# Fewer filling steps in a recurrence round, and the late weight casts spread anew

## The edit

`FILL` gives how many filling steps a round takes, by its number modulo 6; their sum over six rounds goes from ten to nine. The casts of the rounds stay at their rounds (105 of them up to round 365). Behind the rounds, one cast follows each of the query blocks 0 to 52 (before: 11 to 52), and three follow each of the tiles 0 to 11 of the last projection (before: four for each of tiles 2 to 13, until all are issued). The nine pairs in the first output projection stay. The casts are the same 224 in the same order.

```diff
-FILL = (2, 2, 1, 1, 2, 2)
+FILL = (2, 1, 2, 1, 2, 1)
...
             for tt in range(2, 11):
                 pool.wait_ge(*at("p_pj", 0, tt, 3))
                 pool_cast(2)
-            for g in range(11, 53):
+            for g in range(0, 53):
                 pool.wait_ge(*at("p_q", g))
                 pool_cast(1)
-            for tt in range(2, 14):
+            for tt in range(12):
                 pool.wait_ge(*at("p_pj", 2, tt, 3))
-                pool_cast(4)
-            pool_cast(len(jobs))
+                pool_cast(3)
+            assert job[0] == len(jobs)
```

## The program it belongs to

```python
D_MODEL, SEQ, MEM_LEN = 2048, 2048, 256
hn = rmsnorm(h); proj = hn @ w_in                 # 2048 x 4384: pool columns, r, k, v, low-rank inputs
pool_out = pool_mixer(proj[:, :1024])             # trailing means over 2/4/8/16, then 256x256 maps
rwkv_out = rwkv7_mixer(proj[:, 1024:])            # 16 heads of 64: S_t = S_{t-1}(diag(w_t) + a_t b_t^T) + v_t k_t^T
h = h + concat(pool_out, rwkv_out) @ w_out        # first output projection
q = rmsnorm(h) @ w_q; k, v = rmsnorm(mem) @ w_kv  # 4 heads of 512, 256 memory tokens
h = h + softmax(q @ k.T / sqrt(512)) @ v @ w_o    # last output projection
g = argmax(rmsnorm(h) @ w_group + b_group)        # top-1 of 4 groups, then top-2 of its 4 experts
h = h + sum(gate[e] * (silu(t @ w_gate[e]) * (t @ w_up[e])) @ w_down[e])
out = rmsnorm(h)
```

## Baseline

| | before |
|---|---|
| median of 3 runs | 3242.38 us |
| the profiled execution | 3249.88 us |
| its span, slowest core (5) | 3248.3 us |
| spans of the cores | 3188.6 to 3248.3 us |
| TensorE matmul busy | 2651.1 us (82%), mean clock 0.919 |
| VectorE, ScalarE, GpSimd busy | 47%, 40%, 27% |
| DMA queue of GpSimd (software) | 345.86 MB, 51.8% of 16 engines |
| chain that ended last | TensorE 51%, DMA 20%, issue 9% |

### Its profile

The page is one execution under the profiler, slowest core; times in us unless marked ns, Lnnn a source line. Parts: engine busy times, 40 slices in busy tenths (PEclk is TensorE's granted clock), DMA queues, the critical chain, the costliest instruction groups (busy, mean ns, idle before and its releaser), DMA issues.

```text
span 3248.3 us, 69615 instructions; the slowest of 8 cores (3188.6 to 3248.3 us)
## 1 busy us (share of the span) xinstructions
PE 2651.1 (82%) x25764; PEld 1389.1 (43%) x25764; DVE 1532.7 (47%) x2484; ACT 1307.5 (40%) x2639; POOL 883.6 (27%) x1102
## 2 busy tenths in 40 slices
PE   2678989999988967667999999979950888888786
PEld 2334444444544435445444455445530444344343
DVE  4515556666666654445343333233444344444444
ACT  4424455555555534344222222233320344444444
POOL 0012231232243352221000011000003365555555
PEclk9989999999999988887999999989975899999898
DMA  8587658766756559985798299559999566777774
GB/s 216 125 134 123 114 92 134 117 107 120 133 113 123 109 95 146 162 142 123 194 198 259 52 109 110 175 129 203 207 179 173 187 250 248 262 281 284 250 262 160
DMA packets 155705, 535.88 MB, mean 165 GB/s; under 512 B 39600, under 2 KB 56752, under 8 KB 129328
## 3 DMA queue, kind: packets, MB, share of 16 engines
q0 software_dynamic: 87792, 345.86, 51.8%
q1 hardware_dynamic: 61824, 151.55, 18.5%
q10 hardware_dynamic: 5760, 34.02, 3.0%
HBM read 710.06 MB, written 293.08 MB: 309 GB/s over the span
## 4 chain that ended last, share of the span: by engine, by line
PE 51%; DMA 20%; issue 9%; DVE 6%; another core or an unknown queue 5%; POOL 4%; ACT 4%; DVEq 0%; SPq 0%; ACTq 0%; POOLq 0%
PE bk L497 51%; DMA h_s<-big 4%; DMA big<-h_s,big 4%; DMA big<-rkv_s 3%; DMA wdb<-wd_l 2%; DMA rkv_s<-big 2%; DMA big<-x 2%; DMA wgb<-wg_l 1%; POOL big L2296 1%; DVE big L2068 1%; DMA big<-h_s 1%; POOL big L2304 1%; DVE big L1494 1%; ACT big L1068 1%
## 5 line engine op out<-in xcount | busy, mean ns | idle before, releaser
L497 PE MATMUL bk<-big 64*64 64x64 bf16 (+7 forms) x25508 | 2621.0, 276 | 573.5 <-DVE big L1481 86.0
L497 PEld LDWEIGHTS bk<-big 64*64 64x64 bf16 (+3 forms) x25508 | 1358.3, 110 | 1831.8 <-issue 992.0
L1692 DVE TENSOR_TENSOR big<-bk,big 128x512 f32<-128x512 f32 x128 | 85.6, 688 | 295.4 <-PE bk L497 277.9
L1259 ACT ACTIVATE big<-big 128x512 bf16<-128x512 f32 x128 | 80.5, 629 | 341.9 <-DVE big L1692 338.3
L1604 DVE TENSOR_TENSOR big<-bk,big 128x512 bf16<-128x512 f32 x192 | 132.1, 688 | 145.6 <-PE bk L497 145.4
L2068 DVE TENSOR_TENSOR big<-big 128x2048 f32<-128x2048 f32 x48 | 109.8, 2293 | 152.0 <-DMA big<-h_s,big 150.4
L1393 ACT ACTIVATE big<-bk 128x512 bf16<-128x512 f32 x96 | 57.0, 594 | 308.3 <-PE bk L497 308.3
L1193 ACT ACTIVATE big<-bk 128x256 bf16<-128x256 f32 x256 | 97.8, 382 | 169.5 <-PE bk L497 169.0
L2074 DVE SCALAR_TENSOR_TENSOR big<-big 128x2048 f32<-128x2048 f32 x48 | 112.8, 2351 | 99.3 <-POOL big L2325 95.3
L1412 ACT ACTIVATE big<-bk,big 128x512 f32<-128x512 f32 x192 | 131.9, 689 | 52.6 <-PE bk L497 52.6
L1513 DVE SCALAR_TENSOR_TENSOR big<-bk,big 128x512 f32<-128x512 f32 (+1 forms) x108 | 80.7, 747 | 147.8 <-ACT big L1094 87.8
(11 more groups left out here) (167 smaller groups left out, 2467.8 us busy)
## 6 DMA issues: line engine op xcount, KB each, us to landing
big<-x SPq DMA_DIRECT2D x32, 1024.0 KB, 7.9
wgb<-wg_l POOLq DMA_DIRECT2D x64, 512.0 KB, 17.2
wub<-wu_l POOLq DMA_DIRECT2D x64, 512.0 KB, 16.3
wdb<-wd_l POOLq DMA_DIRECT2D x64, 512.0 KB, 14.8
h_s<-big ACTq DMA_DIRECT2D x32, 1024.0 KB, 16.0
rkv_s<-big SPq DMA_DIRECT2D x96, 256.0 KB, 7.5
big<-rkv_s SPq DMA_DIRECT2D x96, 256.0 KB, 8.3
big<-w_in POOLq DMA_DIRECT2D x34, 512.0 KB, 11.6
```

What stands on the lines that cost most here:

```text
L497: return pe.e.matmul(o, lhsT=lhsT, rhs=rhs, start=start, stop=stop)
L1259: act.e.activation(out=junk, in_=hb[hb_slot(st, tt)][:, db * 512:(db + 1) * 512], func=AF.Square, accum_out=sts[tt % 4][:, db:db + 1]).the ...
L1692: dve.e.tensor_tensor(out=hb[hb_slot(st, tt)][:, ds_], in0=bank("p_pj", st, tt, db), in1=hb[hb_slot(st, tt)][:, ds_], op=ALU.add).then_inc ...
```

## On the chip

The changed kernel takes 3208.01 us (median of 3204.77, 3208.01 and 3212.04) against 3242.44 us before, so the medians differ by 34 us.

What follows compares the result with a forecast made beforehand. The prediction took TensorE to bound the early mixer rounds and full DMA engines the later ones beside the key/value weights. Terms 25 + 30 - 8 + 20 = 67 us less; it predicted 3178 us, 3135 to 3222 in 8 of 10 cases.

Steps and rivals of the forecast that it cites:

- The ranking: Token ranking after the last projection: casts end before it, VectorE stays busy until about 2480 us, some 20 us gained.
- The early rounds: First 307 mixer rounds: fewer filling steps, 0.15 us less each, 47 us of TensorE work, of which 25 us credited.
- The later rounds: Key/value steps moved to rounds 328 to 396: fewer meet casts and read-backs, others fall where TensorE idles, 30 us less.
- The start of the first projection: First output projection: loading the first output-weight chunks and last mixed rows later costs about 8 us.

Runs made afterwards that it cites:

- two further profiles: Kernel before with the first four output-weight chunks and mixed rows 12 to 14 loaded later: placed at round 395 (ratio 0.9992), or also held by an event (3254.22 us).

## Review

### Why the time fell within the forecast range, and three of the four terms missed

**The cause of the gain.** The kernel became 38 us faster (ratio 0.9882, 0.9845 to 0.9919), most of it because GpSimd has finished its weight casts when the ranking of the tokens needs it. From the last projection's last add to the first expert weight gather the cores took 94.1 us before and 41.4 us after; from that add to the last weight gather they took 799.2 and 759.1 us, 40 less. With the casts respread alone the kernel took 0.9904 of the time before (0.9867 to 0.9941, 31 us less), and its experts' first matmul came 94 us behind that last add in place of 132 us, as in the full change. With the filling pattern alone it took 0.9963 (0.9928 to 0.9997), and in that profile the first projection's first add came at 1543.2 us against 1540.6 before.

**The ranking: right mechanism, half the size.** Forecast were 20 us: VectorE's ranking work would end near 2480 us whether or not GpSimd was free, and GpSimd would be out of its casts before. In the changed kernel the casts are indeed gone by then, and the ranking does end at 2484 us. The failed step is to have read VectorE's busy time as the whole ranking, and so to have put the ranking's end before the change too early. Part of the ranking is GpSimd's: its splits of the tables took 2.75 and 8.15 us from 2501.53 us on, after the casts; VectorE had stopped at 2473 us and waited 34 us for matmuls on these tables, and the first token gather went out at 2513.30 us, 118 us behind the last projection. After the change it goes out 89 us behind it (all this on the slowest core of each profile). In the mean of the cores that is 114.1 and 89.1 us, 25 us gained. The second part wasn't in the forecast: the gather also lands sooner, in 4.5 us on the chain of the changed kernel's slowest core in place of 15.5 us on that of the one before. Before, it was issued 14 us behind the five expert weight gathers that had waited for the casts too, with the DMA share at 0.98; after, 42 us behind them, with the share at 0.15 ahead of it. On the mean of the cores the experts' first matmul starts 131.5 us behind the last projection before and 93.9 us after, 38 us gained, and the experts add the other 2. The ranking could have gained more: VectorE's instructions that now run at the same time as GpSimd's splits took 3.20 and 12.28 us on the slowest core, and 0.62 and 5.21 us before, when GpSimd only issued a cast and filled buffers with zeros beside them: 9.6 us more on the chain. GpSimd's own three took 10.43 us in place of 8.15. The 12.28 us are the same on all eight cores, and in the kernel with the casts respread alone; no run keeps the two engines' instructions apart, so that the one slows the other is read from these times and not shown by an experiment. The Trainium skill, "DMA: Bandwidth & Descriptors", section "SWDGE vs HWDGE vs iDMA", says that a DMA which converts the type can be issued only from GpSimd. All casts of this trace are issued there, so their waits stand in that one program, ahead of its other work.

**The early rounds: right.** Forecast were 25 us, of 47 us of TensorE work moved out of the first 307 rounds. Measured: 7.0 us up to round 7, and 22.2 us in rounds 7 to 289; against the two further profiles with the rounds as before, 4.6 to 6.8 and 15.0 to 16.6 us. The text ahead of the prediction puts the start of the rounds at about 410 us, the end of the first output projection at about 1750 and that of the last projection at about 2415 us. That is wrong: the copy of round 7 starts at 273 us on average, and on the slowest core the last adds of the two projections start at 1788 and 2395 us. The sum doesn't use these times.

**The later rounds: wrong.** Forecast were 30 us less, because fewer key/value steps (the memory's key/value projection, one step a round) would meet casts and read-backs and the rest would fall where TensorE idles. This is the step of the prediction that failed outright: it took the idle time of TensorE for room, and didn't count that the moved steps bring their weight loads with them. Rounds 289 to 385 took 11.7 us more (some 18 us against the two further profiles with the rounds as before). In parts: rounds 289 to 331 took 19.4 us less (162.5 to 143.1), rounds 331 to 367 10.4 us more (131.8 to 142.2), rounds 367 to 385 20.7 us more (40.5 to 61.2). The 18 last ones had no filling before and carry a key/value step now: 1.15 us each, more than the estimated 0.92 us of such a step's matmuls, although the granted clock rose from 0.73 to 0.89 there. The DMA share rose from 0.69 to 0.90 in them (slowest core of each profile), and the chain after runs for 23 us over a load of key/value weights. The idle time couldn't be filled for nothing. And the full stretch only moved: DMA share 0.99 and clock 0.79 between 1275 and 1420 us, with a read-back of 40.9 us on the chain. When the key/value steps were packed into rounds 327 to 373, rounds 289 to 385 grew by another 22.6 us, some 10 of them the moved steps' own matmuls (an estimate). When the casts were taken out from beside them, rounds 331 to 367 fell to 112.8 us: that stretch is held by the DMA engines. The Trainium skill, "Trainium Kernel Development and Optimization", section "Key Constraints", says that DMAs of the SyncE, ScalarE and GpSimd queues run on the same 16 engines. The trace agrees: SyncE's read-backs of 256 KB land in 33.4 us beside GpSimd's casts and weight loads, and in 6.2 us when the casts are gone.

**The start of the first projection: right mechanism, a third of the size.** Forecast were 8 us for the later loads of output weights and mixed rows (rows of the mixers' output that the projection reads); the failed step is the size of this term: the step from round 385 to the projection's first add grew by 22.4 us (44.2 to 66.6). Three mixed rows and four weight chunks wait for the key/value steps, since they are written where those steps work, and in the changed kernel the last of the steps comes in round 395, near the end of the rounds: on core 4 the rows go out at 1511.7 and the chunks at 1513.4 us, 2 us ahead of the five chunks that always came last. TensorE then stood 15.7 us for the rows and 5.8 us for weights. In the kernel before, with nothing but these loads held until round 397, the step grew to 69.9 us, with a wait of 28.7 us for the rows.

The sum of the forecast was 25 + 30 - 8 + 20 = 67 us (by it the time would be 3175 us, 3 less than the forecast states); measured on the mean of the cores it is 29 - 12 - 22 - 2 + 40 = 33 us. The misses in the later rounds and at the projection are partly made up by the one in the ranking, so it is partly luck that the time of 3208 us lies within the range of 3135 to 3222 us, and it says little for the sum.

**Open.** Why the filling pattern alone shows 0.9963 while the mean span of its profile doesn't move: in the time, its part is anything from 1 to 23 us. And how much of the difference between 31 us with the casts alone and 38 us together is noise or the lower clock (0.79 in place of 0.94) that one profile of the former shows among the experts.

### What to carry to other kernels

An engine's queue of long waits delays everything behind it in program order, so ask of a late background transfer not only when its data are needed but which small steps of a critical exchange stand behind it. A wait that goes can also bring two engines' work together that ran apart before, so look at what will now run at the same time. Moving filling from busy rounds into idle ones pays only if the target is idle for want of TensorE work; here it waited on DMA, and the moved work kept the places for the next stage's loads occupied. Before a buffer's last reader is moved later, look at which loads wait for it, and hold an experimental load back by an event, not by its place in a program.

### What the runs showed of the hardware

A cast (a copy of a 1 MB float32 piece to 0.5 MB of bf16, DRAM to DRAM) is not free even where the DMA engines aren't full. When all 105 casts of the changed kernel's rounds were pulled forward to rounds 0 to 312, 13 more of them in rounds 7 to 289 (94 in place of 81) cost 37.4 us, 2.9 us each, in rounds whose DMA share rose only from 0.65 to 0.72 on core 4; 10 fewer in rounds 331 to 367 gave back 29.4 us, 2.9 us each. In rounds 289 to 331, four fewer changed little (143.1 to 142.1 us), and the eleven casts that the change moves from the last projection into the attention cost nothing that shows there (332.1 us from the first projection's last add to the last projection's first before, 331.8 after). So the 2.9 us aren't a price for every place. In the early rounds TensorE's granted clock fell from 0.97 to 0.95, and 11685 weight loads were done in the 860 us in place of 12156; which wait carries the price there wasn't tried.

VectorE and GpSimd are both slower beside each other in the ranking: four VectorE instructions of 128x1024 bf16 took 5.21 us while GpSimd issued a cast and filled buffers with zeros, and 12.28 us beside GpSimd's three of 128x1536, which took 8.15 us with VectorE mostly idle and 10.43 us beside it.

TensorE's granted clock follows its filling: in rounds 367 to 385 it was 0.73 (mean of the cores) with no filling steps and 0.89 with one a round.
